# Cutting the projection products of a streaming encoder's first stage in halves instead of thirds

## The edit

The products are cut in two pieces of four slices instead of three of three, three and two. A period has six pieces in place of nine, and the small groups of TensorE are put in other places between them; `pair_rows` goes ahead of the first piece, `from_state` directly behind `key_products`, the first half of `turn` directly behind `solve_head`, `turn_gates` directly behind `carry_over`, `sum_gates` directly behind `solve_rest`, and the period ends with `state_update` and the second half of `turn`. The orders of all other engines stay.

```diff
-        THIRDS = (range(0, 3), range(3, 6), range(6, KT))
+        HALVES = (range(0, 4), range(4, KT))
 
         def period(p):
             t, f, n = state_tile(p), front_tile(p), turn_tile(p)
-            parts = [(g, ks) for g in products(p) for ks in THIRDS]
+            parts = [(g, ks) for g in products(p) for ks in HALVES]
...
             if f is not None:
                 spread_gates(f)
                 turn_keys(f)
+            if t is not None:
+                pair_rows(t)
             fill(0)
             if t is not None:
-                pair_rows(t)
+                pair_update(t)
             fill(1)
-            if t is not None:
-                pair_update(t)
-            fill(2)
             if f is not None:
                 key_products(f)
+            if t is not None:
+                from_state(t)
+            fill(2)
+            if t is not None:
+                solve_head(t)
+            if n is not None:
+                turn(n, 0)
             fill(3)
             if t is not None:
-                from_state(t)
+                carry_over(t)
+            if gates_tile(p) is not None:
+                turn_gates(gates_tile(p))
             fill(4)
             if t is not None:
-                solve_head(t)
-            fill(5)
-            if t is not None:
-                carry_over(t)
-            if n is not None:
-                turn(n, 0)
-            fill(6)
-            if gates_tile(p) is not None:
-                turn_gates(gates_tile(p))
-            if t is not None:
                 solve_rest(t)
-            fill(7)
             if gates_tile(p) is not None:
                 sum_gates(gates_tile(p))
+            fill(5)
             if t is not None:
                 state_update(t)
             if n is not None:
                 turn(n, 1)
-            fill(8)
```

## The program it belongs to

```python
hp = layer_norm(jnp.concatenate([meta, x_prompt], axis=1), ln_in_g, ln_in_b)
...
proj = hp @ w_in[l]
qkv, conv_state = short_conv(proj[..., :CONV_CH], conv_buf, w_conv)
q = l2_normalize(qkv[..., :DN_QK].reshape(B, L, DN_HEADS, DN_DK)) * DN_DK ** -0.5
k = l2_normalize(qkv[..., DN_QK:2 * DN_QK].reshape(B, L, DN_HEADS, DN_DK))
...
kk = jnp.einsum('bhnid,bhnjd->bhnij', k, k)
A = jnp.where(strict, beta[..., :, None] * kk * decay, 0.0)
T = A + jnp.eye(chunk, dtype=A.dtype)
W = lax.linalg.triangular_solve(T, (beta * jnp.exp(G))[..., None] * k, ...)
U = lax.linalg.triangular_solve(T, beta[..., None] * v, ...)
...
def step(S, xs):
    u = U_c - jnp.einsum('bhck,bhkv->bhcv', W_c, S)
    o = jnp.einsum('bhck,bhkv->bhcv', qd_c, S) + jnp.einsum('bhij,bhjv->bhiv', qk_c, u)
    S = gt_c[..., None, None] * S + jnp.einsum('bhck,bhcv->bhkv', kd_c, u)
    return S, o
```

## Baseline

| | before |
|---|---|
| median of 3 runs | 1047.31 us (1044.83 to 1050.42) |
| the profiled execution, span of its slowest core (core 7) | 1044.9 us |
| TensorE matmuls (PE) busy | 828.2 us (79%) |
| VectorE (DVE) busy | 591.5 us (57%) |
| ScalarE (ACT) busy | 463.0 us (44%) |
| GpSimd (POOL) busy | 410.4 us (39%) |
| products of the first stage | 44.9 to 572.8 us of the span |
| PE busy, 150 to 200 us and 250 to 300 us | 48.96 and 48.12 of 50 us |
| granted TensorE clock in the same two stretches | 0.93 and 1.00 |

### One profiled run, no edit

One profiled execution on the slowest core, in us unless ns is written; L12 is line 12 of the kernel. 1 busy time (PEld: TensorE's weight loads), 2 busy tenths in 40 slices (PEclk: granted clock), 3 DMA queues, 4 the chain that ended last, 5 costly groups with the idle time before them and its releaser, 6 DMA issues. The chain is left out here.

```text
span 1044.9 us, 19836 instructions; the slowest of 8 cores (1027.3 to 1044.9 us)
## 1 busy us (share of the span) xinstructions
PE 828.2 (79%) x7214; PEld 748.0 (72%) x7214; DVE 591.5 (57%) x1269; ACT 463.0 (44%) x1254; POOL 410.4 (39%) x1106
## 2 busy tenths in 40 slices
PE   0468989999999999888898405358988489999994
PEld 0357878888878888777887304356767379999994
DVE  4645668787777787576444205246543356664555
ACT  2454865655665665655312201324231145553331
POOL 2500368787787788778700005470700000000000
PEclk9987989998999999999899555577786679999997
DMA  8412344444434433364341443453010085556531
GB/s 205 166 44 68 88 98 105 105 99 105 105 78 105 121 101 91 87 158 107 100 115 60 118 51 86 117 169 102 2 47 16 3 297 184 183 184 188 176 122 41
DMA packets 140529, 114.87 MB, mean 110 GB/s; under 512 B 70780, under 2 KB 123804, under 8 KB 140432
## 3 DMA queue, kind: packets, MB, share of 16 engines
q1 hardware_dynamic: 120848, 111.24, 37.8%
q10 hardware_dynamic: 19584, 2.36, 1.5%
HBM read 92.01 MB, written 21.56 MB: 109 GB/s over the span
## 5 line engine op out<-in xcount | busy, mean ns | idle before, releaser
L146 PE MATMUL a_product<-a_h_hi,a_w_hi 128*128 128x384 f32 (+4 forms) x544 | 197.4, 363 | 15.5 <-ACT a_gate_work L1147 5.8
L1346 POOL TENSOR_TENSOR a_lane_t<-a_lane_a,a_lane_n 128x60 f32<-128x60 f32 (+24 forms) x449 | 155.2, 346 | 114.8 <-DMA a_lane_a<-scratch_at_lanes 79.9
L147 PE MATMUL a_product<-a_h_lo,a_w_hi 128*128 128x384 f32 (+4 forms) x544 | 181.2, 333 | 0.0
L148 PE MATMUL a_product<-a_h_hi,a_w_lo 128*128 128x384 f32 (+4 forms) x544 | 180.8, 332 | 0.0
L1348 POOL TENSOR_TENSOR a_lane_n<-a_lane_n,a_lane_t 128x60 f32<-128x60 f32 (+24 forms) x449 | 158.1, 352 | 35.2
L146 PEld LDWEIGHTS a_product<-a_h_hi,a_w_hi 128*128 128x128 f32 x544 | 109.9, 202 | 24.2 <-ACT a_gate_work L1147 6.3
L2811 DVE TENSOR_TENSOR c_w_lo<-c_raw,c_w_hi 128x1024 fp32r<-128x1024 f32 x64 | 78.5, 1226 | 62.6 <-ACT c_w_hi L2756 62.5
L147 PEld LDWEIGHTS a_product<-a_h_lo,a_w_hi 128*128 128x128 f32 x544 | 110.5, 203 | 0.1
L148 PEld LDWEIGHTS a_product<-a_h_hi,a_w_lo 128*128 128x128 f32 x544 | 110.3, 203 | 0.1
L846 DVE SCALAR_TENSOR_TENSOR a_row<-a_pre,a_taps,a_row 128x384 f32<-128x384 f32 (+2 forms) x156 | 90.1, 579 | 10.7 <-ACT a_row L1130 6.5
L2756 ACT ACTIVATE c_w_hi<-c_raw 128x1024 fp32r<-128x1024 f32 x64 | 67.5, 1054 | 43.3 <-PE c_product L148 39.5
(11 more groups left out here) (315 smaller groups left out, 1879.6 us busy)
## 6 DMA issues: line engine op xcount, KB each, us to landing
c_raw<-in_w_ff SPq DMA_DIRECT2D x64, 512.0 KB, 4.6
a_x<-in_x SPq DMA_DIRECT2D x16, 512.0 KB, 3.3
a_lane_a<-scratch_at_lanes SPq DMA_DIRECT2D x60, 128.0 KB, 3.0
a_own_staged<-in_w_own SPq DMA_DIRECT2D x14, 512.0 KB, 5.4
a_raw<-in_w_kv SPq DMA_DIRECT2D x9, 512.0 KB, 4.6
scratch_proj<-a_row SPq DMA_DIRECT2D x8, 576.0 KB, 3.5
a_kc<-scratch_proj SPq DMA_DIRECT2D x15, 256.0 KB, 4.1
a_vc<-scratch_proj SPq DMA_DIRECT2D x15, 256.0 KB, 3.6
```

The source lines that it names most:

```text
L146: pe.matmul(out, w_hi, x_hi, start=first, stop=False)
L147: pe.matmul(out, w_hi, x_lo, start=False, stop=False)
L148: return pe.matmul(out, w_lo, x_hi, start=False, stop=last)
L1346: pool.tensor_tensor(term, left, right, ALU.mult).then_inc(s["lane_steps"], 1)
```

## A guess before measuring

It took TensorE's in-order work plus waits as the bound; 1.5 to 2 us lost in each of ten periods, some 5 in the first five, 1 to 2 gained in the last three: +17 us, 1064 us, range 1049 to 1078.

## Measured

New time over old: 1.030, so slower.

The changed kernel took 1080.8 us (median of 5 runs, 1076.1 to 1084.37) beside 1047.9 us for the kernel before. The ratio is 1.030 with a 95% interval of 1.027 to 1.033: some 31 us slower. One execution of each kernel was in a slower state of the chip and is left out of the ratio. The forecast had the direction but only half of the size, and the measured time lies above its range.

A forecast was written before the change was run, and what follows sets the result against it.

The forecast's parts named there:

- TensorE's queue bounds the stage, and no work is added: Between 150 and 300 us TensorE, busy 47 to 49 of every 50 us, sets the time; no matmul added or removed.
- The first turn would idle about 1.5 us a period: Directly behind `solve_head`, ending 1.1 us after its release, TensorE idles about 1.5 us for rows coming 2.6 us after it.
- The second turn at the period's end delays the scaling of the values, and the key transposes with it: Second turn right before the next period's values: subtraction and scaling on VectorE slip about 0.9 us; key transposes wait for scaling.
- Cutting in six pieces instead of nine saves 0.6 us a period: Three of nine cuts per period go, 0.2 us each, 0.6 per period; over 18 periods about 10 us at most.
- `pair_rows`, released sooner, gives VectorE about 1 us back: `pair_rows` released 1.6 us sooner was to give VectorE back about 1 us, against the losses of the turns.
- Waits of 0.4 us a period go: 0.4 us of old waits was to go, counted against the losses from the two turns' new places.
- A period loses 1.5 to 2 us by all this: Net estimate: 1.5 to 2 us lost in each of the ten periods with a turn and a solve.
- Some 5 us in the first five periods, 1 to 2 us won in the last: First five periods lose some 5 us, the turn coming sooner against the same rows; the last three gain 1 to 2 us.

## Review

### Why the prediction was too low

**The main cause.** The first half of the turn was moved directly behind `solve_head`. It reads normalised rows that VectorE finishes 2.5 us after it has released `solve_head`, and no product stands between any more. So TensorE waits there in each of the ten periods that have both a turn and a solve, 1.3 us on average, and up to 4.6 us in the two ahead of them. Putting only this move back brought the kernel from 3.0% to 1.0% above the time before, 1059.2 us against 1080.8. With both halves of the turn back it was 0.5% above, 1051.8 us. In the trace of core 4, TensorE's waits in the ten periods rose from 13.8 to 36.3 us and in the two periods ahead from 3.1 to 8.6, together +28 us of the 33 us that these periods lost: +17.8 at the first turn, +6.7 at `solve_head`, +7.5 at the key transposes, and 4.0 less elsewhere. The other 5 us are TensorE's longer busy time for the same matmuls (299.3 and 304.2 us), at a granted clock of 0.94 instead of 0.96 in the ten periods and 0.89 instead of 1.00 in the two.

The forecast was 1064 us, +17 us. Its steps, read on single periods in which the clock did not fall ("undisturbed"), fared as follows.

- *TensorE's queue bounds the stage, and no work is added.* Right: its busy time in the whole kernel is 828.2 us before and 830.3 after.
- *The first turn would idle about 1.5 us a period.* Right: 1.38 us in an undisturbed period.
- *The second turn at the period's end delays the scaling of the values, and the key transposes with it.* Right: the scaled values are ready 0.8 us later in the period, and the transposes wait 0.68 us in each. With the first turn put back, putting the second back too brought an undisturbed period from 27.1 to 26.7 us and the time from 1.010 to 1.005 times that before, though these two intervals (1.006 to 1.014 and 1.002 to 1.008) overlap.
- *Cutting in six pieces instead of nine saves 0.6 us a period.* Too much. An undisturbed period less its waits was 25.2 us (25.95 less 0.74) and is now 24.9 (28.50 less 3.59): 0.3 us.
- *`pair_rows`, released sooner, gives VectorE about 1 us back.* This step failed. VectorE did gain: from the scaled values to the residue, which releases `solve_head`, it took 13.1 us before and 12.3 after. But TensorE, with two of fourteen product slices and two cuts fewer on the way, reached `solve_head` in 10.8 us from the same point instead of 12.4, so its wait there doubled, from 0.75 to 1.53 us (1.44 with both turns put back). The 1 us that was counted as won is 0.8 us lost. A gain of the engine that is waited for is worth something only where the waiting engine does not gain more.
- *Waits of 0.4 us a period go.* Right: those other than at `solve_head` were 4.0 us in the ten periods on core 4 and are gone.
- *A period loses 1.5 to 2 us by all this.* This sum failed too. The terms as written, 1.5 and 0.9 lost against 1, 0.4 and 0.6 won, add up to 0.4 us, so that the forecast came as near as it did is luck. Measured are 2.5 us between undisturbed periods (26.0 and 28.5): 1.38 at the turn, 0.68 at the key transposes and 0.78 at `solve_head`, less 0.3 for the cuts. Done as a chain, the sum would have come out right: rows ready 17.0 us into the period, then everything that the new order puts behind the turn, 11.4 us instead of 8.05, gives 28.5 us. That the 17.0 us stayed what they were is known only from the run: the scaled values came 0.8 us later, and VectorE took 0.8 us less from there to the residue.
- *Some 5 us in the first five periods, 1 to 2 us won in the last.* Mis-sized: the two periods ahead of the ten alone lost 9 us on core 4 (39.3 to 48.3 us), 5.5 us of it in waits and the rest by a granted clock of 0.89 instead of 1.00. The two periods behind the ten won nothing that both cores show (49.8 to 53.2 us on core 4, 50.2 to 49.9 on core 7). Also, ten times 1.5 to 2 with these two terms gives 18 to 24 us, not 17.
- *The clock was left out.* With idle time ahead of `solve_head` and again ahead of the turn, TensorE's granted clock fell to 0.50, its lower level of 1.2 GHz, for some 3 us or more around the solve and the turn in 7 or 8 of the ten periods on every core. With both waits filled by full matmuls of real data, whose results nobody reads, the granted clock of the ten periods went from 0.94 to 0.99 and the kernel from 1.030 to 1.019 times the time before (the intervals, 1.027 to 1.033 and 1.013 to 1.026, do not meet): 11 us. The kernel before has falls too (4 and 3 of ten periods on cores 4 and 7, granted clock 0.96), so not all of these 11 us are new. By TensorE's busy time on core 4 the change adds 4.9 us in the twelve periods, and some 8 us if the 0.3 us a period that the cuts saved are added back, an estimate from one execution of each kernel; filling the waits of the kernel before was not tried.

The page "TensorE: Matmul & The Clock Gate" of the Trainium skill (Part 1) says that a clock gate on the array is set by how busy TensorE has lately been. The run with full matmuls agrees (0.94 to 0.99). The run with matmuls of 4 rows of zeros in the same places does not fit, if busy means the profile's busy time: TensorE was busy 302 of 311 us, and the granted clock was 0.91. The measurement decides here; whether the rows or the zeros made the difference was not tried apart.

The move that costs 2.0% in the changed kernel costs 0.5% in the kernel before: there it also makes the turn wait 1.4 us in each of ten periods, but the other waits shrink from 13.8 to 9.2 us and the clock falls no more often. The clock makes a good part of the difference by TensorE's busy time in the twelve periods on core 4: the move adds 6.7 us to it in the changed kernel (297.5 to 304.2) and takes some 2 us off in the kernel before (299.3 to 297.3). This is read from one execution of each; no run fills the waits of the kernel before.

### What to carry to other kernels

To price a move in an in-order queue to a place where the engine will wait, follow the chain around a whole period: the time until the moved group's input is ready, counted from the period's start, plus all that the new order puts behind the group. Where one engine releases two groups one after the other, keep a piece of independent work between them, or the distance of the two releases becomes idle time. Where waits flank a stretch of small matmuls, read the granted clock there and behind it too, since a fall there can cost as much as the wait and can take back what a shorter wait gives.

### What the runs showed of the hardware that was not expected

Added matmuls made the kernel faster: 150 full ones in ten periods and 32 in the two ahead brought it from 1080.8 to 1067.8 us, with the granted clock of the ten up from 0.94 to 0.99 on core 4, while matmuls of 4 rows of zeros, 150 in the ten as well, did not (1087.0 us, 0.91). And less waiting can go with a slower clock: with the second turn alone put back, the waits in the ten periods fell from 36.3 to 32.5 us on core 4, but the clock fell in ten of ten periods instead of eight, the granted mean was 0.87 instead of 0.94, and the time did not change (1079.2 us).
